# Expert tiles that hold 32 slots of each token block: the scatter as 32-row matmuls, one slot transpose, a gather by two lists

### What is the reference?

```python
def hier_moe(x, w_group, b_group, w_expert, b_expert, w_gate, w_up, w_down):
    ...
    g_val, g_idx = lax.top_k(g_prob, 1)
    ...
    e_val, e_idx = lax.top_k(e_prob, EXPERT_TOP_K)
    ...
    hid = jax.nn.silu(jnp.einsum('td,edf->tef', t, w_gate)) * jnp.einsum('td,edf->tef', t, w_up)
    hid = hid * combine.astype(hid.dtype)[:, :, None]
    out = jnp.einsum('tef,efd->td', hid, w_down)
    return out.reshape(B, S, D)
```

### What does the change do?

A tile still has 64 rows for each of two experts, but they are now 32 slots of token block 0 and 32 slots of token block 1 (`PART`). So each run of 32 rows scatters to one block alone, and the scatter is eight matmuls of 32 rows, in two waves of four on four banks, with a semaphore between the waves. The matrix of slot weights shrinks from 256 to 128 columns, with one transpose for two. Each token block is gathered by a list of its own (256 columns for 512). In the narrow mixtures gate and up now go to two banks, as matmuls of 256 columns. The three further tiles are now taken when an expert has more than 32 tokens in either block. GpSimd copies the slots in eight pieces of 32 slots for four of 64.

```diff
-MAX_TILES = SEQ // TILE
+PART = TILE // NT
+MAX_TILES = P // PART
...
     def gather_part(self, pe, bank, k, i):
...
-        return pe.matmul(bank[:, :], self.src[:, i, k * P:(k + 1) * P], self.pick[i], start=i == 0, stop=i == 1)
+        return pe.matmul(bank[:, i * SEQ:(i + 1) * SEQ], self.src[:, i, k * P:(k + 1) * P], self.pick[i], start=i == 0,
+                         stop=True, skip_group_check=True)
...
+                for b, cols in halves:
+                    if m == 0:
+                        self.wait_before(pe, f"freed{b}", turn, q, j)
+                    for k in range(4):
+                        kk = 4 * m + k
+                        for e in range(2):
+                            mm = pe.matmul(T.bank[b][e * TILE:(e + 1) * TILE, 0:self.F], self.xs[e][:, kk, :],
+                                           ws[e][:, k, cols], start=kk == 0, stop=kk == KT - 1, skip_group_check=True)
...
         if self.wide:
-            into_hidden(2, T.bank[5]).then_inc(ready(5), 1)
-
-        scatter_half(0)
+            into_hidden(0, ((4, slice(0, self.F)),))
+            into_hidden(2, ((5, slice(0, self.F)),))
+        else:
+            into_hidden(0, ((4, slice(0, self.F)), (5, slice(self.F, 2 * self.F))))
+
+        self.wait_before(pe, "freed6", turn, q, j)
+        self.wait_before(pe, "freed7", turn, q, j)
+        self.scatter_first(pe).then_inc(self.tile_sem("half_scattered", over), 1)
         self.wait_tile(pe, "hid_ready", turn, q, j, 1)
...
-        scatter_half(1)
+        self.wait_tile(pe, "half_scattered", turn, q, j, 1)
+        self.scatter_second(pe, False)
         self.wait_tile(pe, "weigh_ready", turn, q, j, 2 * NT)
...
-        for i in range(NT):
-            mm = pe.transpose(T.bank[w][:, i * P:(i + 1) * P], self.weigh[:, i, :], net.ident[:, :])
-        mm.then_inc(ready(w), 1)
...
+        pe.transpose(T.bank[5][:, 0:P], self.weigh, net.ident[:, :]).then_inc(ready(5), 1)
...
+    def scatter_first(self, pe):
+
+        for c in range(2):
+            for i in range(NT):
+                mm = self.scatter_part(pe, c, c, i, False)[2]
+        return mm
+
+    def scatter_second(self, pe, last):
+
+        return [self.scatter_part(pe, 1 - c, c, i, last) for c in range(2) for i in range(NT)]
+
+    def scatter_part(self, pe, e, c, i, last):
+
+        rows = slice(e * TILE + i * PART, e * TILE + (i + 1) * PART)
+        return i, c, pe.matmul(self.net.T.bank[2 * i + c][:, :], self.scatter[rows, :],
+                               self.y[rows, c * 512:(c + 1) * 512], start=False, stop=last, skip_group_check=True)
...
-            s(dve.tensor_scalar(self.pick[i], net.iota[:, :], self.slot_of[:, 0, i:i + 1], None, ALU.is_equal))
...
+            slots = net.iota[:, i * SEQ:(i + 1) * SEQ]
+            s(dve.tensor_scalar(self.pick[i], slots, self.slot_of[:, 0, i:i + 1], None, ALU.is_equal))
...
+        s(dve.tensor_scalar(self.meta[0:1, self.more_at:self.more_at + EX // 2], pos[0:1, 2, 0:EX // 2], float(PART), None,
+                            ALU.is_gt))
...
             for e in range(2):
-                pool.tensor_copy(self.xs[e][:, 4 * m:4 * m + 4, :],
-                                 self.xg[:, 4 * m:4 * m + 4, bass.ds(at[e] + tile * TILE, TILE)])\
-                    .then_inc(self.tile_sem("slots_copied", over), 1)
+                for i in range(NT):
+                    pool.tensor_copy(self.xs[e][:, ks, i * PART:(i + 1) * PART],
+                                     self.xg[:, ks, bass.ds(at[e][i] + tile * PART, PART)])\
+                        .then_inc(self.tile_sem("slots_copied", over), 1)
```

More of the change, by code:

```diff
@@ L3151, in __init__ @@
         self.mid_units = 3 if self.wide else 1
-        self.in_tile = {"ready4": 2, "ready5": 2 if self.wide else 1, "ready6": 1, "ready7": 1, "slots_copied": 4,
-                        "weigh_ready": 2 * NT, "silu_ready": 1, "hid_ready": 1}
+        self.in_tile = {"ready4": 2, "ready5": 2, "ready6": 1, "ready7": 1, "slots_copied": 8,
+                        "weigh_ready": 2 * NT, "silu_ready": 1, "hid_ready": 1,
+                        "half_scattered": 1}
         for b in range(4, 8):
@@ L3157, in __init__ @@
         pairs = self.experts // 2
-        counts = {"peaks_ready": 1, "route_exps": 1, "choice_ready": 1, "slots_ready": NT, "meta_ready": 1,
+        counts = {"route_exps": 1, "choice_ready": 2, "slots_ready": NT + 1,
                   "logits_kept": 1 + (n == 2), "gathered": KT, "blank_ready": 2, "before_loaded": 16, "pair_read": self.experts, "units_read": pairs * self.mid_units}
@@ L3164, in __init__ @@
         counts["weigh_free"] = pairs * (1 + OVER)
+        counts["half_scattered"] += 1
         self.shared = {"moe": counts}
@@ L3171, in __init__ @@
             self.hidT = a.take(self.ft * P, self.ft, P)
-            self.weigh = a.take(NT * P, NT, P)
+            self.weigh = a.take(P)
+            a.take(P)
         assert a.at == NORMED
@@ L3177, in __init__ @@
             self.hidT = a.take(self.ft * P, self.ft, P)
-            self.weigh = a.take(NT * P, NT, P)
+            self.weigh = a.take(P)
         self.y = a.take(D)
-        self.scatter = a.take(SEQ)
-        self.pick = [a.take(PAIRS) for _ in range(NT)]
+        self.scatter = a.take(P)
+        self.pick = [a.take(SEQ) for _ in range(NT)]
         G, E, EX = self.G, self.E, self.experts
@@ L3198, in __init__ @@
         self.pos = a.take(3 * EX, 3, EX)
+        self.starts = a.take(NT * EX, NT, EX)
         self.before = a.take(P)
-        self.meta = a.take(EX + EX // 2, rows=1).bitcast(I32)
+        self.more_at = NT * EX
+        self.meta = a.take(self.more_at + EX // 2, rows=1).bitcast(I32)
         if n == 2:
@@ L3239, in tensor @@
         t = T.open(pe, (self.tag, "rank"), free)
[L3240 to L3244, removed]
+        both = A.rearrange("p i e -> p (i e)")
+        pe.matmul(t[:, 0:2 * E], self.before, both, start=True, stop=True, skip_group_check=True)
+        T.close((self.tag, "rank"), pe.matmul(t[:, 2 * E:4 * E], net.ones[:, 0:P], both, start=False, stop=True,
                                               skip_group_check=True))
@@ L3269, in tensor @@
         pe.wait_ge(self.s("blank_ready"), base("blank_ready") + 2)
-        pe.wait_ge(self.s("meta_ready"), base("meta_ready") + 1)
+        pe.wait_ge(self.s("slots_ready"), base("slots_ready") + NT + 1)
         for b in range(4, 8):
             pe.sem_inc(self.s(f"over_ready{b}"), 1)
+        pe.sem_inc(self.s("half_scattered"), 1)
+        pe.sem_inc(self.s("over_half_scattered"), 1)
         with pe.Fori(0, self.turns) as turn:
@@ L3283, in tensor @@
                         pe.sem_inc(self.s(f"over_freed{b}"), OVER * self.in_tile[f"freed{b}"])
+                    pe.sem_inc(self.s("over_half_scattered"), OVER)
                 self.tensor_tile(pe, first, turn, q, None)
@@ L3286, in tensor @@
             T.uses[b] += self.turns * self.pairs * self.in_tile[f"ready{b}"]
-        w = 5 if self.wide else 4
-        pe.wait_ge(T.freed[w], T.uses[w])
-        for i in range(NT):
[L3291 to L3296, removed]
+        pe.wait_ge(T.freed[5], T.uses[5])
+        pe.wait_ge(T.freed[6], T.uses[6])
+        pe.wait_ge(T.freed[7], T.uses[7])
+        self.scatter_first(pe).then_inc(self.s("half_scattered"), 1)
+        pe.wait_ge(self.s("half_scattered"), base("half_scattered") + self.experts // 2 + 2)
+        for i, c, mm in self.scatter_second(pe, True):
+            T.close((self.tag, "out", 2 * i + c), mm)
         T.turns[tuple(range(BANKS))] = 0
@@ L3306, in tensor @@
             else:
-                groups = [read(q, 0), used(4, q, 1), used(7, q, 1)]
+                groups = [read(q, 0), used(5, q, 1), used(7, q, 1)]
             release += [g for g in groups for _ in range(2)]
@@ L3343, in wait_before @@
         eng.wait_ge(*self.count(what, turn, q, OVER if j is None else j, 0))
[L3345 to L3351, removed]
     def load_more(self, eng, turn, q):
-        return eng.value_load(self.meta[0:1, bass.ds(turn * self.pairs + (q + self.experts), 1)], min_val=0, max_val=1)
+        return eng.value_load(self.meta[0:1, bass.ds(turn * self.pairs + (q + self.more_at), 1)], min_val=0, max_val=1)
     def tensor_tile(self, pe, first, turn, q, j):
@@ L3368, in weights, with into_hidden @@
             return ws
-        def into_hidden(n0, t):
+        def into_hidden(n0, halves):
             for m in range(2):
                 if n0 == 0:
-                    self.wait_tile(pe, "slots_copied", turn, q, j, 2 * (m + 1))
+                    self.wait_tile(pe, "slots_copied", turn, q, j, 4 * (m + 1))
                 ws = weights(n0 + m, 4)
[L3376 to L3380, removed]
+                for b, cols in halves:
[6 more added lines that the diff above has]
+                                           ws[e][:, k, cols], start=kk == 0, stop=kk == KT - 1, skip_group_check=True)
+                    if m == 1:
+                        mm.then_inc(ready(b), 1)
```

(113 more changed lines are left out.)

### What does the profiler show before the change?

The page is one execution under the profiler, slowest core; times in us unless marked ns, Lnnn a source line. Parts: engine busy times, 40 slices in busy tenths (PEclk is TensorE's granted clock), DMA queues, the critical chain, the costliest instruction groups (busy, mean ns, idle before and its releaser), DMA issues.

```text
span 1863.2 us, 23597 instructions
## 1 busy us (share of the span) xinstructions
PE 1717.7 (92%) x7676; PEld 911.8 (49%) x7677; DVE 802.6 (43%) x1437; ACT 399.4 (21%) x728; POOL 182.3 (10%) x380
## 2 busy tenths in 40 slices
PE   7998899899989989999989999999989988888886
PEld 6644333677633348755865495454443323323232
DVE  7833201787540044876576877556730000000002
ACT  3342311222231121132242200121141101010111
POOL 0210122000012211000000000000011101010110
PEclk9899999999979989999999999999999999999999
DMA  9006499575419980624412344433469999999995
GB/s 379 37 1 272 193 416 422 201 283 211 170 70 385 422 342 26 249 91 192 192 46 97 152 181 161 166 124 124 183 246 423 422 422 422 422 422 422 422 422 235
DMA packets 70739, 468.96 MB, mean 252 GB/s; under 512 B 7881, under 2 KB 12657, under 8 KB 15361
## 3 DMA queue, kind: packets, MB, share of 16 engines
q1 hardware_dynamic: 66304, 457.56, 60.1%
q10 hardware_dynamic: 4352, 10.35, 1.6%
HBM read 466.82 MB, written 1.06 MB: 251 GB/s over the span
## 4 chain that ended last, share of the span: by engine, by line
PE 65%; DMA 18%; DVE 12%; issue 2%; ACT 1%; SPq 0%; DVEq 0%; POOL 0%; ACTq 0%; POOLq 0%
DMA ring_sb<-stream 18%; PE bank L411 14%; PE bank L3379 11%; PE bank L305 7%; PE bank L406 5%; PE bank L3422 4%; PE bank L3389 4%; DVE ring_sb L505 3%; PE bank L3316 2%; PE bank L292 2%; PE bank L338 2%; PE bank L1277 1%; PE bank L2453 1%; PE bank L1267 1%; PE bank L1713 1%
## 5 line engine op out<-in xcount | busy, mean ns | idle before, releaser
L3379 PE MATMUL bank<-ring_sb,scratch_sb 128*64 128x512 f32 x1536 | 345.6, 597 | 54.1 <-DMA ring_sb<-stream 47.3
L3379 PEld LDWEIGHTS bank<-ring_sb,scratch_sb 128*64 128x64 f32 x1536 | 113.0, 137 | 283.7 <-issue 229.9
L505 DVE TENSOR_TENSOR ring_sb<-ring_sb 128x2048 f32<-128x2048 f32 x76 | 176.8, 2326 | 96.3 <-PE bank L411 47.5
L3540 DVE TENSOR_TENSOR scratch_sb<-scratch_sb,bank 128x256 f32<-128x256 f32 (+1 forms) x32 | 17.7, 554 | 406.3 <-PE bank L3379 279.6
L3422 PE MATMUL bank<-ring_sb,scratch_sb 128*64 128x512 f32 x768 | 171.9, 596 | 0.0
L3545 DVE COPY scratch_sb<-bank 128x512 f32<-128x512 f32 x32 | 22.1, 691 | 277.6 <-PE bank L3422 277.6
L411 PE MATMUL bank<-ring_sb,scratch_sb 128*128 128x512 f32 x280 | 124.3, 601 | 8.7 <-DVEq L506 5.5
L3656 ACT ACTIVATE scratch_sb<-bank 128x256 f32<-128x256 f32 (+1 forms) x96 | 47.1, 491 | 379.2 <-PE bank L3404 202.7
L411 PE MATMUL bank<-ring_sb 128*128 128x512 f32 x288 | 127.1, 592 | 1.3 <-DVEq L506 1.3
L305 PE MATMUL bank<-xT_sb,ring_sb 128*128 128x256 f32 x576 | 125.7, 380 | 0.0
L3389 PE MATMUL bank<-scratch_sb 128*128 128x512 f32 x256 | 123.7, 606 | 0.0
(11 more groups left out here) (441 smaller groups left out, 1998.2 us busy)
## 6 DMA issues: line engine op xcount, KB each, us to landing
ring_sb<-stream SPq DMA_DIRECT2D x432, 1024.0 KB, 11.4
rows_sb<-rows ACTq DMA_DIRECT2D x12, 512.0 KB, 4.9
xT_sb<-xT SPq DMA_DIRECT2D x2, 512.0 KB, 7.6
x_sb<-x SPq DMA_DIRECT2D x1, 1024.0 KB, 19.3
scratch_sb<-bias_by_distance ACTq DMA_DIRECT2D x1, 1024.0 KB, 6.3
out<-x_sb ACTq DMA_DIRECT2D x2, 512.0 KB, 2.6
scratch_sb<-decay ACTq DMA_DIRECT2D x1, 768.0 KB, 4.1
small_sb<-small SPq DMA_DIRECT2D x1, 640.0 KB, 10.8
```

Source lines behind the costliest of these rows:

```text
L505: steps(eng.tensor_tensor(net.slot(o), net.slot(a), net.slot(b), op))
L3379: mm = pe.matmul(t[e * TILE:(e + 1) * TILE, :], self.xs[e][:, kk, :], ws[e][:, k, :], start=kk == 0, stop=kk == KT - 1, skip_group_check=True)
```

### What were the times without the change?

| what | value |
|---|---|
| median of 3 runs | 1867.68 us (1864.36 to 1871.24) |
| profiled execution | 1864.96 us |
| its span | 1863.2 us |
| busy: PE, DVE, ACT, POOL | 1717.7, 802.6, 399.4, 182.3 us |
| chain that ended last: PE, DMA, DVE, issue | 65%, 18%, 12%, 2% of the span |
| mean DMA rate over the span | 252 GB/s |
| gather matmuls (L3316), scatter matmuls (L3389) on that chain | 2%, 4% of the span |

### What happened to the run time?

Faster: a run takes 1.1% less time than it did.

The new kernel takes 1846.81 us (1840.28 to 1850.36, 4 runs) against 1867.18 us, a ratio of 0.9891 with a 95% interval of 0.9868 to 0.9915. It is faster by about 20 us or 1.1%, clear of its interval, where 50 us were forecast. The profiled execution took 1846.58 us, its span is 1844.8 us, 18.4 us less than before.

A forecast was written before the change was run, and what follows sets the result against it. TensorE was taken to bound the narrow loops, the weight stream the wide one. Scatter 29 us, gathers 21 us and picks 2 us, less about 1 us for the final scatter, summed to about 50 us: 1818 us, range 1804 to 1840.

The forecast's parts named there:

- That TensorE bounds the narrow loops and the weight stream the wide one: Expert loops: TensorE sets 14.52 us a pair in two narrow mixtures; weight transfers set 29.86 us per 12-unit pair in the third.
- 1.8 us saved in each of 16 narrow pairs, 29 us: Scatter in the narrow loops: 3.63 us a pair should halve, saving 1.8 us in each of 16 pairs, 29 us.
- the four matmuls of a wave run side by side: Scatter of an expert pair: four 32-row matmuls of each wave run at once, so eight take half of 3.63 us.
- more gate-and-up instructions: Narrow pairs: 0.2 us a pair set against the savings for added gate-and-up instructions and the switches between tile shapes.
- the missing slot transpose: Narrow pairs: one slot transpose fewer saves 0.2 us a pair.
- the weight stream keeps just ahead of the pairs: Narrow loops: loads need 14.9 us against the new 12.7 us a pair, but two of eight pairs lie loaded at the start.
- 4.3 at a time: Evidence for packing: this kernel's 32-row matmuls, 128 of 276 ns in 8.2 us, already run 4.3 at once.
- The gather, 21 us and 2 us for the pick lists: Before all three loops: half the columns save about 7 us each, some lost to eviction; shorter VectorE picks perhaps 2 us.
- The last scatter, 1 us: Behind the expert loops: the final scatter costs about 1 us more.
- The feared other side: An expert exceeds 32 tokens in one block: three more tiles, about 38 us in a narrow mixture; chance of slower 0.07.

### Why the forecast had the direction right and the size wrong

The change makes the kernel 20 us faster because two pieces of work on the path became shorter. These are the gather, which now multiplies 256 columns for 512, and the scatter of each expert pair, now eight 32-row matmuls in two waves for four of 128 rows. With both taken back, and everything else left as in the new kernel, the time is 1871.2 us for 1846.8 us, so these two give 24.4 us; with only the gather taken back it is 1856.6 us, with only the scatter in the loop 1853.8 us. The rest of the change costs 3.7 us by its ratio to the kernel before (1.0020, interval 1.0008 to 1.0032), 5.7 us by the medians; its one large piece is the longer last scatter (6.4 us in the traces). The forecast was 1818 us, a gain of 50 us; each of its terms came out too good. In the two profiled executions the narrow loops gave 12.8 us for 29 us, the way to the loops 17.8 us for 23 us, and the last scatter cost 6.4 us for 1 us.

**That TensorE bounds the narrow loops and the weight stream the wide one: right.** The wide loop changed from 459.5 to 458.8 us, with the same transfer in each pair. The two narrow loops fell by 12.8 us. In the new kernel the stream does hold the last pair of the first loop, by 2.8 us of waiting.

**The step that failed most: 1.8 us saved in each of 16 narrow pairs, 29 us.** The two narrow loops gave 12.8 us. This term broke in two places.

- A pair saved 1.26 us (14.52 to 13.26 us). That the four matmuls of a wave run side by side was right: one more wave behind the first took 0.86 us, the time of one full matmul (two instructions of 0.43 us) and a quarter of four. But a wave that follows matmuls of another shape takes 1.07 us, the two transposes behind the first wave 0.37 us for 0.22 us, and the one slot transpose 0.26 us, where 0.11 us is its time behind 128-row matmuls. The changes of shape cost 0.21 + 0.15 + 0.21 + 0.15 = 0.72 us a pair; the forecast had 0.2 us, and for more gate-and-up instructions as well (those cost 0.04 us). A part of the 0.72 us is not new: the kernel before took 1.91 us for the scatter half behind gate and up and 1.72 us for the other. The forecast also counted 0.2 us for the missing slot transpose; that was the time of two (0.22 us), so 0.11 us was to be had, and the changes of shape ate it up. The Trainium skill, page TensorEngine Tiling (Array Packing), section Tiling Modes, Key Properties, says that a change of the tiling mode, unlike a change of the tile, drains TensorE. The 1.07 us against 0.86 us agree with that.
- Sixteen pairs of 1.26 us make 20.2 us, and the loops gave 12.8 us. In the first pass through the loop TensorE now stands still at the second pair without a releaser that the profile shows, for 1.5 us in the first mixture and 3.4 us in the second; with 128-row matmuls in the loop neither stop is there. And the step that the weight stream keeps just ahead of the pairs failed in the first mixture: two preloaded pairs of eight were not enough, and TensorE waited 2.8 us for weights. What causes the stops stays open: the supply of instructions is a guess, which no run shows. The loss is larger than the 7.4 us between 20.2 and 12.8 us, as the kernel before lost 1.9 us in its second loop, where the first gate-and-up product ran at a granted clock of 0.50 to 0.54 for its first 3 us:

```profile
554.76 8.78 PE bank L3379 x32
```

That four matmuls run side by side held, but the row behind it was misread, so some luck is in it. The forecast took 128 matmuls of 32 rows at 276 ns in 8.2 us for "4.3 at a time". By the same working the kernel before runs matmuls of 128 rows 2.4 at a time (640 of 279 ns in 75.2 us), so the records of successive matmuls overlap without any packing, and 4.3 does not show four side by side:

```profile
L406 PE MATMUL bank<-ring_sb 128*128 128x128 f32 x640 | 75.2, 279 | 2.9 <-DVEq L506 2.9
```

**The gather, 21 us and 2 us for the pick lists (the one-hot lists that VectorE makes): the three mixtures gave 17.8 us together.** The mechanism was right; its limit, the eviction, was named but not priced. The matmuls are shorter, but the eviction of 512 columns by ScalarE takes 0.79 us and follows the one before after 0.965 us. Eight of these fill 7.7 us of the 11.8 us that the gather now takes. The gather also begins at the lower clock, as the windows of the new kernel show (us, busy time and instructions of PE, PEld, DVE, ACT, POOL, granted clock, DMA share, GB/s):

```profile
191.40:193.40 2.00, 1.95 (x5) 1.58 (x6) 1.51 (x6) 1.85 (x2) 0.00 (x0) 0.52 0.03 8
193.40:195.40 2.00, 2.00 (x7) 1.62 (x6) 1.68 (x10) 1.14 (x2) 0.00 (x0) 0.62 0.01 4
195.40:197.40 2.00, 2.00 (x11) 1.76 (x10) 1.82 (x3) 1.59 (x3) 0.00 (x0) 1.00 0.00 0
```

TensorE had been idle for 2.4 us before the first gather matmul; for the first 4 us its granted clock is 0.52 to 0.62, near 1.2 GHz, then 1.00, which is 2.4 GHz. The kernel before began its gather in the same way (0.50 for the first 3 us). In the second mixture it had 0.50 to 0.64 for 6 us and took 19.03 us from the first gather matmul to the first expert product, the new kernel 0.50 to 0.66 for 4 us and 11.82 us. In the run with only the gather taken back, the gather of 512 columns ran there at 1.00 from its start and took 16.07 us. So what the shorter gather gives depends on the clock, by some 3 us in that mixture.

In the wide mixture the gain was 3.4 us and not 7 us. There the chain of the new kernel doesn't go through the gather's matmuls at all. They start at 1354.97, but ScalarE has other work until 1359.20, at the end the filling of tiles with zeros (L3645, L3647), and only then come its eight evictions, one behind the other:

```profile
1355.68 1.06 ACT scratch_sb L3645
...
1357.28 1.92 ACT scratch_sb L3647
...
1359.22 0.79 ACT scratch_sb L3655
...
1365.97 0.79 ACT scratch_sb L3655
```

**The last scatter, 1 us: it costs 6.4 us.** Before, the first output bank needed only the first column half of the last result. The chain of the kernel before, behind its first loop:

```profile
324.17 1.07 PE bank L3294 x2
325.26 0.70 DVE x_sb L3528
```

There 1.09 us pass from the last down product (its end is 324.17) to VectorE's first addition. Now the first wave takes both column halves, so it waits for VectorE's copy of the second half (0.70 us), then come two waves (1.18 and 1.14 us), and each output bank needs both: 3.24 us (314.99 to 318.23). The difference of 2.1 us comes in all three mixtures.

**What was not forecast, and is hardly the change's:** in the new kernel's profiled execution the rest of the program, code that is for the most part unchanged, took 6.5 us longer than in that of the kernel before. The way to the first mixture took 182.9 us, and the stretch from the transposes behind the first mixture to the start of the second 195.5 us. In the kernel before and in the four variants the same two stretches took 178.2 to 181.2 us and 190.8 to 194.6 us. The granted clock of the second was 0.95 to 0.96 in all six; that of the first, from 120 us on, was 0.92 in the new kernel and 0.93 to 0.96 in the others. The variants share most of the new code, so a spread between executions is likely, but with one trace of each kernel that is not shown.

**The feared other side did not come.** It was that an expert has more than 32 tokens in a block, which sends its pair through three further tiles. No expert has so many: each mixture runs one tile per pair, 32 in all, by the 32 products of VectorE on hidden tiles, as before.

### What carries over to other kernels?

Price packed small matmuls with the changes of shape around them: a wave of four ran at full packing (0.86 us), yet the four changes in a pair took back 0.72 us of the 2.02 us that packing (3.63 to 1.72 us) and one transpose less (0.11 us) would have saved. Before a producer's time is halved, look at its consumer's period in the same trace: the kernel before already showed evictions 0.97 us apart behind a gather step of 1.94 us. And a loop whose pair (14.52 us) is already shorter than the transfer of its weights (14.9 us) lives on what was loaded ahead; what it still can give is bounded by that. The 14.9 us are an estimate, half of the 29.84 us that twelve units take in the third mixture.

### What did the runs show that had not been expected?

Matmuls of 32 rows and 512 columns in four row groups with a bank each reached the full fourfold rate: 8 instructions in 0.86 us.

In the first pass of a narrow loop TensorE can stop at the second pair with nothing that it waits for. With the 32-row scatter it stopped for 1.5 us in the first mixture and 3.4 us in the second, and for nearly the same (1.5 and 3.45 us) with the gather alone taken back; with 128-row matmuls in the loop, eight instructions a pair fewer, it did not stop. But with one more wave in the loop, eight instructions more, it stopped for 5.3 us in the first mixture and not at all in the second. So the number of instructions alone does not decide, and the cause is not shown. The product behind a stop can run slower: behind the 3.45 us it took 8.65 us for 6.91 us, at a granted clock of 0.50 (1.2 GHz) for its first 2.3 us, and behind the 3.4 us the clock stayed at 1.00.
